# Part of the conditioning product of a diffusion backbone on VectorE, with TensorE adding its partitions

## The edit

Fourteen chunks, (i=2, k=0 to 7) and (i=4, k=2 to 7), are no longer multiplied on TensorE. For each, VectorE takes the chunk (128 x 2048) twice, once per conditioning row, multiplies it by that row's column of `cond` and adds it into `acc`, which is laid over `modb`. After a piece's last chunk TensorE adds up the partitions of `acc` with a column of ones (two sets of four matmuls for a piece) and adds the bias. The order of the chunks is changed: every round of the first eight has one chunk of piece 2 and then one of piece 1, the last four rounds two chunks of piece 4 and then two of piece 3. TensorE waits for VectorE's count `ada_dve` at each summed chunk and hands its slot back with the next wave that it runs. VectorE takes a group's four chunks of piece 2 ahead of that group's rotary, and the six of piece 4 behind the second rotary. ScalarE evicts pieces 1 and 2 after the second group and 3 and 4 after the third.

```diff
         toki = sb("toki", [P, NBX + 8], I32)
         idx = sb("idx", [P, LANES], I32)
         tabi = sb("tabi", [1, T_N], I32)
+        one_col = sb("one_col", [P, 2, BLK])
 
 
         (ring,) = overlay([("ring", [P, BUFS * RING, CH], F32)])
...
         probT = [hTf[:, 768 * (2 + i):768 * (3 + i)].rearrange("p (h n) -> p h n", h=2) for i in range(2)]
         oT = qT
         lnb = kT[:, :, :].rearrange("p k n -> p (k n)").rearrange("p (v d) -> p v d", v=4)
+        acc = modb[:, :, :].rearrange("p (c v) d -> p c (v d)", c=2)
         rt = kT[:, :, :].rearrange("p k n -> p (k n)")
 
         ps_t = ctx.enter_context(nc.psum_tensor("ps", [P, 8 * 512], F32))
...
         cond_rdy = sem("cond_rdy")
         mt_ps, mt_rdy, hp_act, hp_dve = sem("mt_ps"), sem("mt_rdy"), sem("hp_act"), sem("hp_dve")
 
-        mbias_ld = sem("mbias_ld")
+        mbias_ld, ada_dve = sem("mbias_ld"), sem("ada_dve")
         mblk_saved = [sem(f"mblk_saved{i}") for i in range(2)]
         mblk_ev = sem("mblk_ev")
         mod_ld, mod_used, lnb_ld = sem("mod_ld"), sem("mod_used"), sem("lnb_ld")
...
             if i == 0:
                 return k
             if i < 3:
-                a = (i - 1) * KD + k
-                return qkv_chunk(0, a // 2) + 1 + a % 2
+                return qkv_chunk(0, k) + 3 - i
             if i < 5:
-                a = (i - 3) * KD + k
-                return qkv_chunk(0, 8 + a // 4) + 1 + a % 4
+                return qkv_chunk(0, 8 + k // 2) + 1 + 2 * (4 - i) + k % 2
             return ADA1 + k
 
         def waves_of(c):
 
-            first, count = (2 * c, 2) if c < 8 else (4 * c - 16, 4)
-            return [(1 + a // KD, a % KD) for a in range(first, first + count)]
+            if c < 8:
+                return [(2, c), (1, c)]
+            return [(i, 2 * (c - 8) + a) for i in (4, 3) for a in range(2)]
+
+        SUMMED = [(2, k) for k in range(KD)] + [(4, k) for k in range(2, KD)]
+        MBIAS = (16, 48, 48, 80, 80, 96)
 
         w_qkv, w_o = [w_qkv_a, w_qkv_b], [w_o_a, w_o_b]
         keys = [P, 3 * P, 3 * P]
...
                 n = ada_chunk(i, k)
                 lo = (i % 3) * CH
                 sp.wait_ge(st_free, n + 1)
-                if k == 0:
+                if k == (2 if i else 0):
                     sp.dma_start(mbias[:, i % 2, :], b_ada[i // 3, lo:lo + CH].rearrange("(j n) -> j n", j=G))\
                         .then_inc(mbias_ld, 16)
                 sp.dma_start(raw[:, n % RING, :], w_ada[i // 3].rearrange("(p k) n -> p k n", k=KD)[:, k, lo:lo + CH])\
...
                 pool.dma_start(nv[0, 0].rearrange("t h d -> t (h d)"), qkv[:, 0, 2 * D:3 * D]).then_inc(out_done, 16)
 
                 if l == 0:
+                    pool.wait_ge(st_free, RING + ada_chunk(4, KD - 1) + 1)
                     pool.wait_ge(mblk_saved[0], 32)
                     pool.wait_ge(mblk_saved[1], 32)
                 load_mod(l, 1)
...
                         else:
                             act.wait_ge(st_free, RING + qkv_chunk(l, 4 * g + 3) + 1)
                         act.activation(qkv[:, t, g * D:(g + 1) * D], tile_ps(t), ACT.Copy).then_inc(qkv_ev[l], 1)
-                    if l == 0:
-                        take_ada(1 + g)
-                    if l == 0 and g == 2:
-                        take_ada(4)
+                    if l == 0 and g:
+                        take_ada(2 * g - 1)
+                        take_ada(2 * g)
                 for j in range(PAIRS):
                     act.wait_ge(qk_ps[l], 2 * j + 1)
                     act.activation(qT[:, j, :], ps[:, 4 + 2 * (j % 2), 0:NT * P], ACT.Copy, scale=SCALE).then_inc(qT_ev[l], 1)
...
 
             lo, hi, after = (pe.alloc_register(n) for n in ("block_lo", "block_hi", "block_after"))
 
+            summed = 0
+
             def ada_wave(i, k):
 
-                if k == 2:
-                    pe.wait_ge(mbias_ld, 16 * (i + 1))
+                nonlocal summed
+                n = ada_chunk(i, k)
+                if (i, k) in SUMMED:
+                    pe.wait_ge(ada_dve, SUMMED.index((i, k)) + 1)
+                    if k < KD - 1:
+                        summed += 1
+                        return
+                    for c in range(2):
+                        for j in range(G):
+                            mm(ps[j * BLK:(j + 1) * BLK, ADA_BANK[i], :], one_col[:, c, :], acc[:, c, j * 512:(j + 1) * 512],
+                               start=(i == 2 and c == 0), stop=False)
+                    pe.wait_ge(mbias_ld, MBIAS[i])
+                    for j in range(G):
+                        ins = mm(ps[j * BLK:(j + 1) * BLK, ADA_BANK[i], :], cst[0:G, C_SEL + j * BLK:C_SEL + (j + 1) * BLK],
+                                 mbias[:, i % 2, :], start=False, stop=True)
+                    ins.then_inc(st_free, 1 + summed)
+                    summed = 0
+                    return
+                if k == (KD - 1 if i else 2):
+                    pe.wait_ge(mbias_ld, MBIAS[i])
                 if k == KD - 1:
                     for j in range(G):
                         mm(ps[j * BLK:(j + 1) * BLK, ADA_BANK[i], :], cst[0:G, C_SEL + j * BLK:C_SEL + (j + 1) * BLK],
                            mbias[:, i % 2, :], start=False, stop=False)
-                n = ada_chunk(i, k)
                 wait_chunk(pe, n)
                 for j in range(G):
                     ins = mm(ps[j * BLK:(j + 1) * BLK, ADA_BANK[i], :], cond[:, k, :],
                              raw[:, n % RING, j * 512:(j + 1) * 512], start=(k == 0), stop=(k == KD - 1))
-                ins.then_inc(st_free, 1)
+                ins.then_inc(st_free, 1 + summed)
+                summed = 0
 
             def by_stride(a, k):
                 return a.rearrange("p (c k) -> p k c", k=KD)[:, k, :]
...
                         wait_chunk(pe, n)
                         project(hT, 2, 2 * ck, n % RING, ck == 3, qkv_done[l])
                         if l == 0:
-                            if g == 2 and ck in (0, 2):
-                                pe.wait_ge(mblk_ev, 2 + ck // 2)
+                            if g == 2 and ck == 0:
+                                pe.wait_ge(mblk_ev, 3)
                             for i, kk in waves_of(4 * g + ck):
                                 ada_wave(i, kk)
 
...
                 return ins
 
             v.memset(cond[:, :, :], 0.0).then_inc(cond_zero, 1)
+            chain(v.memset(one_col[:, :, :], 0.0))
+            for cnd in range(2):
+                v.memset(one_col[:, cnd, cnd:cnd + 1], 1.0)
+
+            def add_ada(i, k):
+
+                n = ada_chunk(i, k)
+                wait_chunk(dve, n)
+                for cnd in range(2):
+                    w, by, to = raw[:, n % RING, :], cond[:, k, cnd:cnd + 1], acc[:, cnd, :]
+                    if k == (0 if i == 2 else 2):
+                        ins = v.tensor_scalar(to, w, by, None, ALU.mult)
+                    else:
+                        ins = v.scalar_tensor_tensor(to, w, by, to, ALU.mult, ALU.add)
+                ins.then_inc(ada_dve, 1)
+                dve.drain()
+
             def take_mod(bank):
 
                 mt = ps[:, bank, :].rearrange("p (k v h c) -> p v c h k", k=4, v=2, h=2)
...
             for l in range(LAYERS):
                 if l == 0:
                     for g in range(2):
+                        for a in range(4 * g, 4 * g + 4):
+                            add_ada(2, a)
                         dve.wait_ge(qkv_ev[l], 3 * (g + 1))
                         for t in range(1, NT):
                             hv = qkv[:, t, g * D:(g + 1) * D].rearrange("p (h a b j) -> p h a b j", a=2, b=2, j=16)\
...
                             v.tensor_tensor(x1, tmp[0], tmp[1], ALU.subtract)
                             v.tensor_tensor(x2, tmp[2], tmp[3], ALU.add).then_inc(roped, 1)
                             dve.drain()
+                    dve.wait_ge(st_free, RING + ada_chunk(2, KD - 1) + 1)
+                    for a in range(2, KD):
+                        add_ada(4, a)
                 else:
 
                     dve.wait_ge(bias_ld, 32 * BREP)
```

## The computation

```python
def adaln(cond, w_ada_i, b_ada_i):
    m = jax.nn.silu(cond) @ w_ada_i + b_ada_i
    return jnp.split(m[..., None, :], 6, axis=-1)

def mod_in(x, shift, scale):
    return x * (1 + scale) + shift
...
        sh1, sc1, g1, sh2, sc2, g2 = adaln(c, w_ada[i], b_ada[i])
        h = mod_in(x, sh1, sc1)
        if i % N_MIXERS == 0:
            q, k, v = diff_qkv(h, w_qkv_a[j])
            q = apply_axial_rope(q, cos, sin)
            k = apply_axial_rope(k, cos, sin)
```

## Where the time went without the edit

| | before |
|---|---|
| median of 3 runs | 1338.85 us (1335.91 to 1342.24) |
| profiled execution, its own time / span | 1335.58 us / 1333.8 us |
| TensorE busy over the span | 1131.6 us (85%) |
| VectorE busy over the span | 471.6 us (35%) |
| from 110 to 130 us: TensorE / VectorE busy, granted clock, DMA share | 20.00 / 0.00 us, 1.00, 0.58 |
| from 170 to 190 us: TensorE / VectorE busy, granted clock, DMA share | 20.00 / 0.00 us, 1.00, 0.90 |
| conditioning chunks loaded from 140 to 215 us, issue to landing, min / median | 4.5 / 8.3 us |

### Profiler output for the unedited kernel

How to read it: one execution, slowest core, us unless ns; L and a number is a source line. 1 busy time by engine, 2 the same in 40 slices (tenths; PEclk the granted TensorE clock), 3 DMA queues, 4 the chain that set the end, 5 groups by cost and what they waited for, 6 DMA issues and landing times.

```text
span 1333.8 us, 29278 instructions
## 1 busy us (share of the span) xinstructions
PE 1131.6 (85%) x11200; PEld 602.5 (45%) x11201; DVE 471.6 (35%) x1222; ACT 151.7 (11%) x402; POOL 162.4 (12%) x316
## 2 busy tenths in 40 slices
PE   4899998779889999777765999887967989999863
PEld 1333335445455656433333444444444555555431
DVE  0120206767733333222116002277675323333215
ACT  0110115600000000000002000345000000000000
POOL 3000001210211111111001110000011211111100
PEclk9899998989689999889877999979977999999977
DMA  9876785024998999999996994200239999997993
GB/s 365 311 283 231 303 350 222 1 63 163 379 411 329 414 415 414 415 415 414 415 374 227 118 144 159 80 0 1 79 131 415 412 415 372 415 414 286 414 416 145
DMA packets 79835, 377.78 MB, mean 283 GB/s; under 512 B 14920, under 2 KB 15376, under 8 KB 52136
## 3 DMA queue, kind: packets, MB, share of 16 engines
q1 hardware_dynamic: 61504, 343.48, 65.7%
q0 software_dynamic: 12208, 30.95, 8.6%
q10 hardware_dynamic: 6072, 2.69, 0.7%
HBM read 373.91 MB, written 7.87 MB: 286 GB/s over the span
## 4 chain that ended last, share of the span: by engine, by line
PE 40%; DMA 38%; issue 10%; DVE 6%; ACT 3%; DVEq 1%; POOLq 1%; SPq 1%; POOL 0%; ACTq 0%; PEldq 0%
DMA ring<-in_w_down_dram 36%; PE ps L803 16%; PE ps L956 6%; PE ps L1093 6%; PE ps L1106 4%; PE ps L1076 3%; DMA ring<-in_w_ada_dram 2%; PE ps L779 1%; PE ps L901 1%; POOLq L467 1%; PE ps L889 1%; PE ps L923 1%; DVEq L1143 1%; ACT hT L690 1%; ACT hT L703 1%
## 5 line engine op out<-in xcount | busy, mean ns | idle before, releaser
L1093 PE MATMUL ps<-ring,xs 128*32 128x256 f32 x4672 | 299.9, 411 | 75.1 <-DMA ring<-in_w_up_dram 68.4
L803 PE MATMUL ps<-ring,hT 128*128 128x512 f32 x576 | 254.8, 602 | 9.5 <-ACT hT L637 4.2
L1093 PEld LDWEIGHTS ps<-ring,xs 128*32 128x32 f32 x4672 | 164.5, 117 | 198.4 <-issue 116.2
L803 PEld LDWEIGHTS ps<-ring,hT 128*128 128x128 f32 x576 | 109.6, 192 | 153.6 <-issue 142.0
L1106 PE MATMUL ps<-ring,hm 128*32 128x256 f32 x2336 | 143.7, 382 | 7.8 <-DMA ring<-in_w_down_dram 7.8
L1617 DVE TENSOR_TENSOR hp<-sg,ps 128x128 f32<-128x128 f32 x73 | 21.0, 287 | 304.2 <-ACT sg L741 304.2
L1076 PE MATMUL ps<-yo,place 32*128 32x256 f32 x1800 | 119.9, 394 | 2.4 <-DVE place L1625 2.4
L1624 DVE TENSOR_TENSOR yo<-ps,gt 128x512 f32<-128x512 f32 x73 | 50.5, 691 | 142.9 <-PE ps L1106 142.9
L1076 PEld LDWEIGHTS ps<-yo,place 32*128 32x128 f32 x1800 | 80.2, 185 | 44.5 <-issue 31.6
L1106 PEld LDWEIGHTS ps<-ring,hm 128*32 128x32 f32 x2336 | 67.2, 109 | 73.4 <-DVE hm L1618 18.9
L741 ACT ACTIVATE sg<-ps 128x128 f32<-128x128 f32 x73 | 20.2, 277 | 596.6 <-PE ps L1093 596.6
(11 more groups left out here) (297 smaller groups left out, 825.7 us busy)
## 6 DMA issues: line engine op xcount, KB each, us to landing
ring<-in_w_gate_dram SPq DMA_DIRECT2D x82, 1024.0 KB, 15.0
ring<-in_w_up_dram SPq DMA_DIRECT2D x82, 1024.0 KB, 15.4
ring<-in_w_down_dram SPq DMA_DIRECT2D x82, 1024.0 KB, 15.5
ring<-in_w_ada_dram SPq DMA_DIRECT2D x48, 1024.0 KB, 8.0
ring<-in_w_qkv_a_dram SPq DMA_DIRECT2D x12, 1024.0 KB, 5.4
ring<-in_w_qkv_b_dram SPq DMA_DIRECT2D x12, 1024.0 KB, 14.6
ring<-in_w_o_a_dram SPq DMA_DIRECT2D x4, 1024.0 KB, 10.0
modb<-mdram POOLq DMA_DIRECT2D x8, 512.0 KB, 10.7
```

Source lines behind the costliest of these rows:

```text
L803: ins = mm(ps[:, 2 * t + hf, :], lhs[:, k, t * P:(t + 1) * P], raw[:, slot, kk * D + hf * 512:kk * D + (hf + 1) * 512], start=(k == 0), st ...
L1093: ins = mm(ps[j * BLK:(j + 1) * BLK, 6, 0:W].rearrange("p (a f n) -> p a f n", a=2, f=G), xs[:, k, :], w[:, :, kk * DE:(kk + 1) * DE].rear ...
```

## On the chip

The kernel now needs 0.78% more time.

| | before | after |
|---|---|---|
| median, runs interleaved on one chip | 1337.38 us (4 runs) | 1347.95 us (4 runs, 1346.95 to 1348.67) |
| ratio | | 1.0078, 95% interval 1.006 to 1.0097 |
| span of the profiled execution | 1333.8 us | 1345.6 us |
| TensorE busy / VectorE busy | 1131.6 / 471.6 us | 1130.7 / 532.2 us |
| first projection matmul to first transpose of the attention | 40.15 to 202.80: 162.65 us | 40.90 to 209.89: 168.99 us |

The kernel is 0.8% slower, with an interval clear of 1. Fourteen waves left TensorE, but its busy time, which counts no waits, is 1130.7 us where it was 1131.6: it fell by 6.3 us between the first projection and the attention and rose by 4.3 from there to the experts, where the granted clock averaged 0.85 instead of 0.87.

What follows compares the result with a forecast made beforehand. TensorE was taken to set the end from 54 to 202 us: -13.0 + 3.7 of work, + 6.7 + 2.3 + 2.1 + 1.6 + 2.8 of waits and slow clock, +6.2 us in all, so 1344.5 us, range 1337 to 1352.

Steps and rivals of the forecast that it cites:

- the work taken off TensorE: Projection on TensorE: 14 waves fewer (13.0 us), four sets of ones matmuls more (3.7 us), so 9.3 us leave the path.
- all that follows only shifts: Everything behind the hand-over to attention: a chain that shifts along with it, with no term of its own in the sum.
- the hand-over: Before the attention: TensorE waits for the second eviction, behind ScalarE's DMA issues, 2.8 us.
- the first wait: First round: TensorE wants the first sum at 52.9 us and waits till 59.5, 6.7 us, VectorE being free only at 54.8.
- the last third: Last rounds: slot filled after 4.5 us, two sums take 9.4 more; TensorE is there after 12.35 in one round, 1.6 us.
- the clock: First round, after the wait: the projection loses the same as the first projection did after an idle stretch, 2.3 us.
- The fifth round: Sum behind rotary comes 13.7 us after its group's last projection, TensorE asks at 11.6: a wait of 2.1 us.

## Afterwards

### Why the prediction came out right, and which of its terms were off

The forecast was 1344.5 us, in a range of 1337 to 1352, with a chance of 0.48 for a change within 0.5% and of 0.44 for a kernel slower by more; measured were 1347.95 us, 10.6 more than the kernel before in the same runs (0.8%, interval 0.6% to 1.0%). The range held it, and the main mechanism was the forecast one: waits for VectorE's sums outweigh the work taken off TensorE. The sum, a loss of 6.2 us, was too small.

**Main cause.** TensorE waits in the first round for a sum that VectorE cannot begin before ScalarE's exponential for lambda (a factor that the attention needs later) is there, and its clock falls to half meanwhile: 4.5 us of waiting, about 2.2 us of slow matmuls. With that one sum moved ahead of the wait for lambda the kernel took 1339.75 us, so 8.2 of the 10.6 us hang on it; the same wait put alone into the kernel before made it 6.3 us slower (1344.98 against 1338.68 us). The exponential stood behind DMA issues on ScalarE from 37 to 53.8 us, one of them 6.8 us long; no run moved those.

**The step that failed: all that follows only shifts.** The forecast added nothing for what lies outside the stretch from the first projection to the attention. In the profiled executions that stretch grew by 6.3 us, but the whole by 11.8: 0.75 us arose ahead of it, 3.7 between the attention's first transpose and the experts, 1.0 behind that. Of the 3.7 us, 1.3 are slow matmuls behind the hand-over, a real price of the change; for the other 4.2 us the cause stays open.

**Luck in the sum.** That the 6.2 us of the forecast meet the 6.3 of the traces up to the attention is a matter of errors that cancel: the first wait was put 2.2 us too long, the waits of the last third 1.5 us too short, and 0.5 us of slower single waves were not counted.

**The work taken off TensorE: nearly right, and nearly all spent.** The forecast was 14 waves of 0.93 us less and four sets of matmuls with a column of ones more, 9.3 us net. The sets took 3.8 us. A wave that stands alone in its round takes 1.00 us and not 0.93, about 0.5 us over seven rounds. With the first sum moved ahead of the wait for lambda and the fifth ahead of the rotary the kernel took 1337.69 us, no different from before (ratio 1.0, 0.9982 to 1.0018). In its trace the attention began 160.0 us after the first projection instead of 162.7, so some 2 us of gain are left there, of which the slow matmuls behind the hand-over take 1.2; the rest is too small to show in the time. What else was gained went into the waits of the last third (2.1 and 1.6 us in that kernel) and into the hand-over; the new order of chunks and evictions alone cost 4.5 us (1341.97 us, interval 1.6 to 8.6).

**The first wait: right in kind, wrong in its parts.** The forecast had VectorE free at 54.8 us and 4.7 us for the first chunk, so a wait of 6.7. The opening of a piece is a plain multiplication, 1283 ns for 2048 elements, not 2348, and the wait was 4.5 us. The 4.7 us a chunk were less than four times the 1284 ns for 1024 elements from which they were taken (5.1 us), without a reason given; for the other chunks, 4.6 us measured, they fitted. The table in the Trainium skill's "VectorE: DVE Perf Modes" ("The perf-mode tier table") has fp32 `tensor_scalar` in SBUF at 2x and `tensor_tensor`, with its two tensor sources, at 1x. The multiply-and-add reads two tensors as well, and the trace agrees, 1283 against 2348 ns. For the clock 2.3 us were forecast and about 2.2 measured (a wave of 1.94 us instead of 1.00, a projection of 11.72 instead of 10.50).

**The fifth round: right in the changed kernel.** Forecast 2.1 us, measured 2.0 us, and the projection behind it ran at full speed. In the kernel with the first sum alone moved the same 2.0 us wait was followed by half clock, and its projection took 12.25 us instead of 10.57; the forecast had no term for that.

**The last third: too small.** Forecast 1.6 us in one round, measured 2.0 and then 1.1. The forecast let every chunk land 4.5 us after its slot was freed, the shortest time in its table, whose median was 8.3; the two that counted took about 5.0 and 6.0. So the six sums there bought next to nothing: from the end of the ninth projection to the last wave it took 47.9 us with them and 48.0 with them back on TensorE, a kernel of 1345.88 us whose interval overlaps the changed kernel's.

**The hand-over: the wait right, the low clock behind it missed.** Forecast 2.8 us; the wait before the attention grew from 0.8 to 3.6. That it also lets the clock fall was not in the sum: from the first transpose to the first scores it took 9.57 us instead of 8.28, and 9.46 us in the kernel with the order alone.

**Left open.** From the attention's first scores to the experts the changed kernel's profiled execution took 162.1 us, the kernel before 159.7, and the six experiment kernels 158.3 to 159.8, though four of them have the same hand-over. So the 2.4 us were seen in this one execution only, and whether the kernel always has them is not known. Over the 170 us from the first transpose the granted clock averaged 0.85 in the changed kernel and 0.87 before, which goes with it; why was not settled. The start of the first projection, 0.75 us later in the changed kernel, lay anywhere from 40.05 to 41.01 us in the eight kernels, and those with the changed start-up stand at both ends.

The account up to the attention, in us: -13.0 + 3.8 + 0.5 of work, + 4.5 + 2.2 first round, + 2.0 fifth round, + 2.0 + 1.1 last third, + 2.8 hand-over, together + 5.9; the traces have 168.99 less 162.65, 6.3.

### What to carry to other kernels

Before work is moved to an idle engine, read when that engine is free in its own program order, not how busy it is: here one sum behind a wait for another engine cost most of the loss, and moving that one call cut the time by 8.2 us. A gap opened on a TensorE that had none costs its own length and, where the clock falls in it, the slow matmuls behind it: 2.2 us behind a gap of 4.5, and either nothing or 1.7 behind one of 2.0. And when a ring slot or a PSUM bank is handed on, count the whole chain from the slot's release (landing, then each pass, one behind the other) against the time until the consumer comes back.

### What the runs showed of the hardware

- VectorE took 1283 ns for a plain multiplication of 128 x 2048 f32 and 2348 ns for a multiply-and-add with a second tensor.
- A wait of 4.5 us on TensorE was followed by some 4.5 us of matmuls at a granted clock of 0.50; one of 3.6 us by 3.0 us of it in the changed kernel and some 3.5 us in the kernel with the new order alone.
- Waits of 2.0 us in the fifth round and the last third of the changed kernel left the projection behind them at 10.50 and 10.57 us, so at full speed. In the kernel with the first sum alone moved, the same wait of 2.0 us in the fifth round was followed by half clock and a projection of 12.25 us.
- After the same 4.2 us of standing still, the first projection took between 12.0 and 13.5 us in the eight kernels, as half clock lasted longer or shorter.
- DMA issues on ScalarE's queue followed one another without a gap, 0.45 to 6.84 us each, and the exponential behind them waited for the last.
- A set of column-of-ones matmuls (128x32 weights, 512 columns, four quarters) took 0.93 us, the same as a wave.
